# PSUM bank choice, weight load times and the start of a streaming-encoder layer on eight cores

**Profile.** How to read it: one execution, slowest core, us unless ns; L and a number is a source line. 1 busy time by engine, 2 the same in 40 slices (tenths; PEclk the granted TensorE clock), 3 DMA queues, 4 the chain that set the end, 5 groups by cost and what they waited for, 6 DMA issues and landing times.

```text
span 2764.1 us, 46882 instructions; the slowest of 8 cores (2722.7 to 2764.1 us)
## 1 busy us (share of the span) xinstructions
PE 2446.7 (89%) x11520; PEld 1129.9 (41%) x11520; DVE 1916.6 (69%) x3346; ACT 1722.0 (62%) x2329; POOL 1752.6 (63%) x1938
## 2 busy tenths in 40 slices
PE   1557676999999989999999999999999999999997
PEld 0223232444444444444444444444444444444443
DVE  1365554777868777786877778686777778686763
ACT  0286463675848576684857667584857658485751
POOL 2467455666666766666676766667676666666553
PEclk9779898999999999999999999999999999999998
DMA  9985987777685776767687686768677777867563
GB/s 186 176 211 140 207 179 179 254 215 216 207 236 182 215 229 215 217 213 230 189 218 236 192 243 211 212 198 239 199 207 237 220 215 212 228 183 221 186 183 132
DMA packets 399656, 571.23 MB, mean 207 GB/s; under 512 B 225312, under 2 KB 241696, under 8 KB 381984
## 3 DMA queue, kind: packets, MB, share of 16 engines
q1 hardware_dynamic: 391184, 546.73, 67.5%
q0 software_dynamic: 8208, 21.50, 5.3%
HBM read 434.42 MB, written 104.86 MB: 195 GB/s over the span
## 4 chain that ended last, share of the span: by engine, by line
PE 49%; DMA 16%; SPq 9%; POOL 8%; issue 8%; DVE 6%; ACT 3%; POOLq 0%; DVEq 0%; ACTq 0%
PE pb L482 6%; PE pb L568 6%; PE pb L533 6%; PE pb L554 6%; PE pb L561 6%; DMA rs<-wss 6%; PE pb L527 5%; PE pb L548 5%; SPq L1031 4%; DMA qkT<-qkr 4%; DMA wss<-rs 3%; PE pb L577 2%; SPq L431 2%; POOL rA L897 2%; POOL qkr L895 2%
## 5 line engine op out<-in xcount | busy, mean ns | idle before, releaser
L832 DVE TENSOR_TENSOR_SCAN ti<-av,carry,ta 128x512 f32<-128x512 f32 x128 | 256.7, 2005 | 213.1 <-POOL ta L948 213.0
L920 POOL TENSOR_TENSOR rB<-rA,ob 128x512 bf16<-128x512 f32 x128 | 163.7, 1279 | 297.4 <-DVE rA L801 253.0
L812 DVE SCALAR_TENSOR_TENSOR xc<-pb,dq,xc 128x511 f32<-128x511 f32 (+2 forms) x384 | 286.6, 746 | 39.6 <-ACT xc L633 9.7
L466 PE MATMUL pb<-rt,hT 128*128 128x512 bf16 x1024 | 230.7, 387 | 71.5 <-DMA hT<-hb 71.5
L482 PE MATMUL pb<-rt,hT 128*128 128x512 bf16 x1024 | 255.0, 394 | 41.3 <-DVE ob L837 41.3
L548 PE MATMUL pb<-hT,rs 128*128 128x512 bf16 x1024 | 262.0, 402 | 25.3 <-DMA rs<-wss 25.3
L561 PE MATMUL pb<-retT,rs 128*128 128x512 bf16 x1024 | 245.0, 383 | 20.2 <-DMA rs<-ws 12.1
L577 PE MATMUL pb<-rt,mrg 128*128 128x512 bf16 x1024 | 238.3, 387 | 23.7 <-DMA rt<-wt 11.7
L606 ACT CAST qkr<-rA 128x512 bf16<-128x512 f32 x64 | 39.5, 618 | 347.7 <-POOL rA L897 312.3
L554 PE MATMUL pb<-hT,rs 128*128 128x512 bf16 x1024 | 244.5, 382 | 5.9 <-ACT ta L645 5.9
L568 PE MATMUL pb<-lruT,rs 128*128 128x512 bf16 x1024 | 243.6, 381 | 5.9 <-DMA rs<-ws 4.5
(11 more groups left out here) (101 smaller groups left out, 5441.6 us busy)
## 6 DMA issues: line engine op xcount, KB each, us to landing
rs<-wss SPq DMA_DIRECT2D x720, 256.0 KB, 3.6
rt<-wts SPq DMA_DIRECT2D x120, 1024.0 KB, 7.5
xb<-x SPq DMA_DIRECT2D x64, 512.0 KB, 4.6
hscr<-xb SPq DMA_DIRECT2D x64, 512.0 KB, 3.5
ob<-hscr SPq DMA_DIRECT2D x64, 512.0 KB, 4.6
out<-ob SPq DMA_DIRECT2D x64, 512.0 KB, 10.6
rscr<-rB SPq DMA_DIRECT2D x128, 128.0 KB, 2.4
rs<-ws POOLq DMA_DIRECT2D x48, 256.0 KB, 5.8
```

The costliest lines, as they stand in the source:

```text
L466: i = e.matmul(to, hT[m % 3][:, kc, s * 128:(s + 1) * 128], w[:, kc * 512:(kc + 1) * 512], start=(kc == 0), stop=(kc == 7))
L812: e.scalar_tensor_tensor(xc[p][:, n:512], x[:, 0:512 - n], Q(w, c), xc[p][:, n:512], ALU.mult, ALU.add).then_inc(d_cv, 1)
L832: e.tensor_tensor_scan(ti[p][:], av[p][:], ta[p][:], carry[:, c:c + 1], ALU.mult, ALU.add).then_inc(d_sn, 1)
```

**Timings so far.**

| | before |
|---|---|
| time, median of 3 runs | 2775.94 us (2770.98 to 2972.7) |
| profiled execution: its own time | 2765.63 us |
| its span, slowest core (core 5) | 2764.1 us |
| spans of the 8 cores | 2722.7 to 2764.1 us |
| TensorE (matmul) busy | 2446.7 us, 89% |
| VectorE, ScalarE, GpSimd busy | 1916.6, 1722.0, 1752.6 us (69, 62, 63%) |
| moved by DMA | 571.23 MB, mean 207 GB/s |

**Computes.**

```python
# x (8, 8192, 1024) float32, DEPTH = 1
h = layer_norm(x, ln_in_g, ln_in_b)
q, k, v, g_ret, x_lru, g_lru, m_ret, m_lru = jnp.split(h @ w_in, offsets, axis=-1)
# widths 512, 512, then six of 1024
ret = chunk_retention(rotary(q), rotary(k), v)       # 4 heads, chunks of 64, carried state
ret_branch = (jax.nn.silu(g_ret) * head_group_norm(ret, ...)) @ w_ret_proj
xc = causal_depthwise_conv(x_lru, conv_w, conv_b)    # width 4
hl = rg_lru(xc, w_rg_a, b_rg_a, w_rg_x, b_rg_x, lru_lambda)   # gated linear recurrence
lru_branch = (jax.nn.silu(g_lru) * hl) @ w_lru_proj
merged = (jax.nn.sigmoid(m_ret + b0) * ret_branch + jax.nn.sigmoid(m_lru + b1) * lru_branch)
h = layer_norm(DEEPNORM_ALPHA * h + merged @ w_out, ln_out_g, ln_out_b)
```

**Modification.** It does four things. The entries of `HOLD_US` are replaced by larger ones. A 1 MB load of a weight that was used before is put at most 35 us (`T_AHEAD_US`) ahead of its first use in the plan. The input of iteration 0 is read into four tiles (`ob`) at once, each with a semaphore of its own, its normalized copy goes to parts of `mrg`, and the store to DRAM ("a_sv") is a step of its own; the constants are loaded by steps of the plan in place of one block, the last two ahead of iteration 2. The first casts are put at other times, and a cast or its store that reuses a slot is placed by the store before it and by its first use; iterations 0 and 1 are stretched in the plan by 1.5 and 1.2.

```diff
+PACE = {0: 1.5, 1: 1.2}
 
 
...
         self.put(self.now, *step)
-        self.now += us
+        self.now += us * self.pace
         return self.now
...
@@ -58,6 +62,24 @@
     p.put(at + 11.0, "a_b", m, s)
     p.put(at + 14.0, "a_c", m, s)
     p.put(at + 16.5, "a_t", m, s)
+    p.put(at + 16.6, "a_sv", m, s)
+
+
+def first_norm(p):
+
+    for n, step in enumerate((("x_ld", 0, 0), ("k_ld", 0, K_VEC), ("k_ld", 0, 0), ("x_ld", 0, 1), ("k_ld", 0, 1), ("x_ld", 0, 2),
+                              ("x_ld", 0, 3), ("r_ld", 0), ("k_ld", 0, K_SMALL))):
+        p.put(-40.0 + 0.1 * n, *step)
+    for n, at in ((K_MASK, 14.0), (4, 22.0), (5, 24.0)):
+        p.put(at, "k_ld", 0, n)
+    for s in range(NS):
+        at = -27.0 + 3.4 * s
+        p.put(at, "a_st", 0, s)
+        p.put(at + 3.5, "a_n", 0, s)
+        p.put(at + 6.5, "a_c", 0, s)
+        p.put(at + 8.0, "a_t", 0, s)
+        p.put(-6.0 + 2.5 * s, "a_b", 0, s)
+        p.put(-2.0 + 2.5 * s, "a_sv", 0, s)
 
...
     if cur:
-        p.put(t0 - 20.0, "r_ld", i)
+        if i:
+            p.put(t0 - 20.0, "r_ld", i)
         p.put(t0 + 12.0, "fix", i)
     if 0 <= i - 1 < nm:
...
-    for s in range(NS):
-        input_norm(p, 0, s, -60.0 + 12.0 * s)
+    first_norm(p)
     for i in range(nm + 1):
         t0 = p.now
+        p.pace = PACE.get(i, 1.0)
+        if i == min(2, nm):
+            p.put(t0 - 4.0, "k_ld", 0, 2)
+            p.put(t0 - 2.0, "k_ld", 0, 3)
         first_half(p, i, nm)
         for j in range(8):
             block(p, i, nm, j)
...
 SLOTS = {"t": N_T, "s": N_S}
+FIRST_CASTS = {"t": -26.0, "s": -7.0}
 
...
-    seen = set()
+    seen, kept = set(), {}
     for r, units in rings.items():
         for j, u in enumerate(units):
+            fresh = u[:2] not in seen
+            seen.add(u[:2])
             if j >= SLOTS[r]:
                 at = last[units[j - SLOTS[r]]][0] + ITEM_US + 0.05
-            elif j:
-                at = -50.0 + j + 4 * (r == "s")
+                if r == "t" and not fresh:
+                    at = max(at, first[u][0] - T_AHEAD_US)
+                if fresh:
+                    at = max(at, min(kept.get((r, j - SLOTS[r]), at) + 6.0, first[u][0] - 6.0))
             else:
-                at = -100.0 if r == "t" else -46.0
-            fresh = u[:2] not in seen
-            seen.add(u[:2])
+                at = FIRST_CASTS[r] + 0.1 * j
+                if r == "t" and j >= 2:
+                    at += 18.0
             p.put(at, "cast" if fresh else "load", r, j)
             if fresh:
-                p.put(first[u][0] + 0.5, "keep", r, j)
+                kept[r, j] = max(at + 0.5, min(first[u][0] + 0.5, at + 14.0))
+                p.put(kept[r, j], "keep", r, j)
     return p.order(), rings, {u: last[u][1] for u in last}, bank_table(p)
 
 
-HOLD_US = {"qk": 3.6, "v": 2.8, "y": 3.4, "xl": 6.0, "sc": 1.2, "kv": 2.2, "a": 1.6, "i": 2.4, "mr": 3.0, "g": 3.8, "o": 5.0,
-           "ml": 3.2, "gl": 3.4, "pr": 3.4, "pl": 3.4}
+HOLD_US = {"qk": 5.0, "v": 8.0, "y": 4.5, "xl": 7.6, "sc": 4.0, "kv": 3.5, "a": 2.6, "i": 2.6, "mr": 5.8, "g": 8.3, "o": 5.4,
...
+        def x_tile(a):
+
+            return ob[a] if a < NS else xb[a % 2]
+
+        def h_tile(a):
+
+            return mrg[:, 2 * a:2 * a + 2, :].rearrange("p a b -> p (a b)") if a < NS else hb[:]
+
+        def x_landed(a):
+            return (x0_in[a], 16) if a < NS else (x_in[a % 2], 16 * ((a - NS) // 2 + 1))
+
+        def h_saved(a):
+
...
+                    e.activation(x[:], x[:], AF.Identity, scale=lrs[p][:]).then_inc(a_n, 1)
+                elif k == "a_c" and m:
+                    a = m * 4 + t[2]
                     q.wait_ge(a_h, a + 1)
-                    q.wait_ge(a_hT[1 - p], 16 * ((a + 1) // 2))
-                    e.copy(hb[:], xb[p][:]).then_inc(a_hb, 1)
+                    q.wait_ge(a_hT[(a - 1) % 4], 16 * ((a - 1) // 4 + 1))
+                    e.copy(h_tile(a), x_tile(a)[:]).then_inc(a_hb, 1)
...
             for t in plan:
                 k, m = t[0], t[1]
...
                     a, p = m * 4 + s, s % 2
-                    q.wait_ge(x_in[p], 16 * (a // 2 + 1))
-                    e.bn_stats(lst[:, 0:6], xb[p][:, 0:512])
-                    e.bn_stats(lst[:, 6:12], xb[p][:, 512:1024]).then_inc(a_st, 1)
...
+                elif k == "a_c" and m == 0:
+                    a = t[2]
+                    q.wait_ge(k_ln[1], 16)
+                    q.wait_ge(a_n, a + 1)
+                    e.tensor_tensor(h_tile(a), x_tile(a)[:], lnib[:], ALU.add).then_inc(a_hb, 1)
+                    if a == 3:
...
                     slot_left(q, r, j)
+                    if r == "t" and j == 0:
+                        q.wait_ge(k_ln[1], 16)
+                    if r == "t" and j == 2:
+                        q.wait_ge(a_hT[3], 16)
                     e.dma_start(out=slot_of(r, j)[:], in_=(wt_d if r == "t" else ws_d)[u]).then_inc(w_cast[r][j % SLOTS[r]], 16)
                 elif k == "a_st":
...
-                        constants()
+                    a = m * 4 + t[2]
+                    if a >= NS + 2:
+                        q.wait_ge(*h_saved(a - 2))
+                        q.wait_ge(a_hb, a - 1)
+                    e.dma_start(out=x_tile(a)[:], in_=x_d[a * 128:(a + 1) * 128, :]).then_inc(x_landed(a)[0], 16)
+                elif k == "k_ld":
+                    n = t[2]
+                    if n < 6:
...
                 elif k == "a_t":
                     s = t[2]
-                    a, p = m * 4 + s, s % 2
-                    q.wait_ge(a_h, a + 1)
+                    a = m * 4 + s
                     q.wait_ge(a_hb, a + 1)
                     q.wait_ge(e_ml, 8 * (m - 2))
-                    e.dma_start_transpose(out=hT[m % 3][:, :, s * 128:(s + 1) * 128], in_=hb[:]).then_inc(a_hT[p], 16)
-                    e.dma_start(out=hscr_d[a * 128:(a + 1) * 128, :], in_=xb[p][:]).then_inc(a_sv[p], 16)
+                    e.dma_start_transpose(out=hT[m % 3][:, :, s * 128:(s + 1) * 128], in_=h_tile(a)).then_inc(a_hT[s], 16)
+                elif k == "a_sv":
+                    a = m * 4 + t[2]
+                    q.wait_ge(a_h, a + 1)
```

More of the change, by code:

```diff
@@ L27 @@
 NV = 10
+K_VEC, K_MASK, K_SMALL = 6, 7, 8
 Q_HBA, Q_HBX, Q_HBM0, Q_HBM1, Q_NHSP, Q_QSP, Q_W0, Q_W1, Q_W2, Q_W3, Q_CB, Q_T0, Q_T1 = range(13)
@@ L31 @@
 ITEM_US = 1.75
+T_AHEAD_US = 35.0
+PACE = {0: 1.5, 1: 1.2}
 class Plan:
@@ L39, in __init__ @@
         self.now = 0.0
+        self.pace = 1.0
     def put(self, at, *step):
@@ L231, in with_loads @@
         rings[u[0]].append(u)
-    seen = set()
+    seen, kept = set(), {}
     for r, units in rings.items():
         for j, u in enumerate(units):
+            fresh = u[:2] not in seen
+            seen.add(u[:2])
             if j >= SLOTS[r]:
                 at = last[units[j - SLOTS[r]]][0] + ITEM_US + 0.05
-            elif j:
-                at = -50.0 + j + 4 * (r == "s")
-            else:
-                at = -100.0 if r == "t" else -46.0
-            fresh = u[:2] not in seen
-            seen.add(u[:2])
+                if r == "t" and not fresh:
+                    at = max(at, first[u][0] - T_AHEAD_US)
+                if fresh:
+                    at = max(at, min(kept.get((r, j - SLOTS[r]), at) + 6.0, first[u][0] - 6.0))
+            else:
+                at = FIRST_CASTS[r] + 0.1 * j
+                if r == "t" and j >= 2:
+                    at += 18.0
             p.put(at, "cast" if fresh else "load", r, j)
             if fresh:
-                p.put(first[u][0] + 0.5, "keep", r, j)
+                kept[r, j] = max(at + 0.5, min(first[u][0] + 0.5, at + 14.0))
+                p.put(kept[r, j], "keep", r, j)
     return p.order(), rings, {u: last[u][1] for u in last}, bank_table(p)
-HOLD_US = {"qk": 3.6, "v": 2.8, "y": 3.4, "xl": 6.0, "sc": 1.2, "kv": 2.2, "a": 1.6, "i": 2.4, "mr": 3.0, "g": 3.8, "o": 5.0,
-           "ml": 3.2, "gl": 3.4, "pr": 3.4, "pl": 3.4}
+HOLD_US = {"qk": 5.0, "v": 8.0, "y": 4.5, "xl": 7.6, "sc": 4.0, "kv": 3.5, "a": 2.6, "i": 2.6, "mr": 5.8, "g": 8.3, "o": 5.4,
+           "ml": 6.7, "gl": 5.4, "pr": 6.3, "pl": 5.9}
 def bank_table(p):
@@ L365, in build_program @@
         x_in = [Sem("x_in%d" % i) for i in range(2)]
-        a_hT = [Sem("a_hT%d" % i) for i in range(2)]
+        x0_in = [Sem("x0_in%d" % i) for i in range(NS)]
+        a_hT = [Sem("a_hT%d" % i) for i in range(NS)]
         a_sv = [Sem("a_sv%d" % i) for i in range(2)]
+        a0_sv = [Sem("a0_sv%d" % i) for i in range(NS)]
         a_st, a_mv, a_h1, a_re, a_rs, a_n, a_h, a_hb = [Sem("a_" + n) for n in ("st", "mv", "h1", "re", "rs", "n", "h", "hb")]
@@ L431, in load @@
             e.dma_start(out=slot_of(r, j)[:], in_=(wts_d if r == "t" else wss_d)[u]).then_inc(w_in[r][j % SLOTS[r]], 16)
+        def x_tile(a):
[5 more added lines that the diff above has]
+        def h_saved(a):
+            return (a0_sv[a], 16) if a < NS else (a_sv[a % 2], 16 * ((a - NS) // 2 + 1))
         def Q(i, c):
@@ L463, in pe_program @@
```

(88 more changed lines are left out.)

**Predicted.** The prediction took TensorE to bound 560 to 2560 us (1907.7 of 2000 us busy), with DMA limiting the first 500 us. Waits 60 + mr speed 10 + start 30 = 100 us, 2776 - 100 = 2676 us, range 2625 to 2738.

**Outcome.** New time over old: 0.9753, so faster.

| | before | after |
|---|---|---|
| time, median of 4 runs | 2775.88 us (2770.98 to 2972.7) | 2708.86 us (2701.93 to 2714.13) |
| profiled execution: its own time | 2765.63 us | 2710.92 us |
| its span, slowest core | 2764.1 us | 2709.4 us |
| spans of the 8 cores | 2722.7 to 2764.1 us | 2667.6 to 2709.4 us |
| moved by DMA | 571.23 MB | 571.22 MB |

The changed kernel takes 0.9753 of the time before (95% interval 0.9735 to 0.9772), 67 us less. The two profiled executions differ by 54.7 us, as the one before was 10 us faster than its kernel's median; what follows splits up their difference.

A forecast was written before the change was run, and what follows sets the result against it.

The forecast's parts named there:

- the bank choice: 560 to 2560 us: longer hold entries spread products over PSUM banks, main part of the 60 us from waits.
- the new start: First 500 us: four input tiles read at once, casts behind them; first product some 45 us earlier, 30 us in all.
- Step one: 560 to 2560 us: longer holds cut PSUM bank waits of 36.3 and 29.4 us, within the 60 us counted.
- Step two: 560 to 2560 us: 1 MB loads kept back no longer delay small ones; mr's 25.3 us wait, within the 60 us.
- Step three: 560 to 2560 us: mr products run at 407 ns instead of 379, 22 us over 800; half comes back, 10 us.
- 60 + 10 = 70 us: 560 to 2560 us: 60 us from two thirds of 91.0 us of waits, 10 us from faster mr products.
- Step four: First 500 us: input read into four idle buffers and earlier casts bring the first product some 45 us forward, saving 30 us.
- the forecast's own warning: First 500 us: DMA share already 0.83, 415 us of work, no byte goes away, so at most 85 us can be saved.
- strongest way to no change: Bank waits move to other products, early stage stays DMA-bound: only some 35 us come, 2741 us; within 2% given 0.18.

**Why the prediction was right, and for partly wrong reasons.**

The forecast was 2676 us, in 2625 to 2738, faster by over 2% at 0.78. Measured: 2708.9 us, ratio 0.9753 (0.9735 to 0.9772), 67 us saved where 100 were forecast. The time lies in the range and the direction holds, but in part by luck: the bank choice, from which it expected most of the steady gain, and the new start, from which it expected 30 us, gave nothing that the runs can tell. The gain came from the later 1 MB loads, which it named in half a sentence.

**The main cause.** The gain comes from one condition in the plan: a 1 MB load of weights is issued at most 35 us ahead of its first use, and no longer as soon as its buffer is free. With this condition alone on the kernel before, the ratio was 0.9743 (0.9726 to 0.9761). With everything else of the change and without this condition it was 0.9973 (0.9936 to 1.0011), no difference. The mechanism is seen in the trace: before, in the iteration looked at, three 1 MB loads went out within 4 us, as three buffers came free together at the end of its first half. A 256 KB load issued in that stretch took 12.6 us to land, and the output stores landed in a median of 10.6 us. ScalarE had to wait for such a store before it could overwrite the buffer, 46.2 to 78.9 us in 2000 on each of the eight cores, and TensorE waited for a PSUM bank that ScalarE had yet to empty, then for a small load. With the lead a small load at the same place landed in 5.0 us, the store in a median of 3.3 us over the kernel, and these waits of ScalarE and TensorE, at that place, were gone.

The Trainium skill, page "DMA: Bandwidth & Descriptors", section "Queues, rings and completion order", says that SyncE owns one row of rings and that each DMA engine takes descriptors from a ring in order. By that, a small load issued behind 3 MB comes behind them, and the trace fits, with 12.6 us in the burst and 5.0 us at the same place without it. No run here separates this order in one queue from DMA engines that are simply full, with a share of 0.99 to 1.04 in that stretch.

**Step one, bank waits go because the table of holds spreads the choice: wrong.** The forecast took two thirds of 91.0 us of waits on the slowest core away; 65.7 us of them were bank waits, and it laid these to the table. The changed kernel with the old table of holds took 0.9737 of the time before (0.9699 to 0.9775), no slower than with the new. With the old table and with the new the mean of the eight cores is the same: the g product (the gate of the retention) waited 54.2 us for its bank before and 45.0 or 44.9 us after (45.5 with the lead alone, so this fall too came with the loads), and the second gate product of the recurrence 7.0 us before and not at all after (29.4 us before on the slowest core, which is not typical here). That bank was late for want of a landed output store: in the iteration looked at, the store took 12.9 us to land, and ScalarE sat idle 7.92 us for it before it could empty the bank. Where the new table freed the bank without the lead, the load of the next product, mr (a gate of the merge), took the time over: 55.5 us of waits on the core that had 29.4 + 25.3. And some of the waits did move: the output product waited 18.0 us in the mean where it had waited 3.2. A worth of the table too small to show, below 1 us an iteration, is not excluded: with the lead and the old start, iterations 3 to 14 took 154.3 us with the old table and 153.5 with the new.

**Step two, the small load no longer stands behind the big ones: right, and under-weighted.** mr waited 25.3 us before (23.2 in the mean of the cores) and not at all after.

**Step three, the clock: right, and mis-sized.** The forecast took half of 22 us of slow mr products, 10 us; all of it came back, as the mean of a matmul of mr went from 407 to 379 ns, and others had been slow as well. TensorE's clock fell to 1.2 GHz in the pause of each iteration on the slowest core, and stayed there for 3.4 or 6.8 us; in the one looked at, the pause lasted from 1296.9 to 1302.1 us with one product in it, and the clock fell at 1300.6 us. Time lost to the lower clock from 560 to 2560 us, summed from the clock record as (1 - share) times length, went from 35.8 to 6.8 us on the slowest core and from 22.2 to 2.6 us in the mean of the eight. Counted only while TensorE worked, it is 19.6 and 2.5 us in the mean. So the steady iterations, 3.7 us shorter in the mean (157.3 to 153.7), split into about 2.0 us of waits (a mean of 87.7 to 63.0 us in those 2000) and 1.3 us of clock; the rest is not assigned. Twelve of them make 44 us where the forecast had 60 + 10 = 70 us: it took too many of the waits away and too little of the clock.

The Trainium skill, page "TensorE: Matmul & The Clock Gate", section "A second HAM failure mode: psum-queue depth-cycling", reports a kernel whose matmuls have a median of 379 ns, the figure at full clock, while drops of the clock between groups cost throughput. The trace agrees: the median of mr was 379 ns before too, and only its mean of 407 ns gave the drops away.

**Step four, the new start brings 30 us: wrong.** The first product did come earlier, by 22.5 us in the mean (54.3 to 31.8 us) where 45 was forecast, but this was worth nothing in the end. The kernel before with the lead and the new table, but with the old start, took 0.9709 (0.9681 to 0.9737), so the new start brought no gain over it. The trace shows the lead of the first product shrinking: on the slowest core the first pair of recurrence gate products starts at 125.8 us and not at 147.6, but the second already at 147.6 us against 157.3, and iteration 1 at 227.0 against 236.2. What lies before is a stretch with the DMA engines full; 50 to 100 us in the changed kernel, third number from the end the clock, then the DMA share:

```profile
50.00:100.00 50.00, 12.48 (x40) 4.47 (x40) 5.08 (x8) 0.00 (x0) 10.46 (x16) 0.65 1.07 215
```

TensorE works 12.5 of 50 us there, while six casts of 512 KB originals, three of 2 MB ones and the stores of rows and weights are under way; the chain of waits has 37.45 us in one of the small casts. Putting six stores out of the way of the transposes left a wait of 28.2 us where it had been 28.9. So the forecast's own warning, that no byte goes away and the DMA share is 0.83 in the first 500 us, was the stronger argument, and the 30 us should have been close to none. That full DMA engines are what bounds this stretch is argued from the share and from that failed try, not shown by a run with fewer bytes.

Iteration 2 then lasts 187.5 us with the new start and 174 to 175 us with the old one, so the lead over the old start, 4 to 6 us at its beginning, turns into a loss. One part of it is known: the new rule for casts put those of the two output weights later, and the output products waited 22.5 us for them. With just these two casts back at their old place the wait was 11.1 us and iteration 2 took 183.7 us. The other 9 us or so were not tracked down.

**Against the other side.** The forecast's strongest way to no change had the bank waits moving to other products and the early stage bound by DMA, 2741 us. The first happened in part (the output product's 3.2 us became 18.0), and the second fits the traces without being shown. The kernel was faster all the same because the loads, which the forecast had counted as a side effect, carried the gain.

**What to carry to other kernels.**

When several buffers of a ring come free together, loads issued at once are a burst, and everything urgent that shares the queue pays for it: give large prefetches a planned lead and let small loads and stores go first. Two waits that follow one another on the critical engine and hang on the same burst are one wait: here the removal of the first alone gained nothing, and removing the burst took both. Read the waits on more than the slowest core before giving them a price, since its 29.4 us for one bank were 7.0 us in the mean of the eight. A product whose mean duration is above its median was here the sign of clock drops after a pause, and removing the pause returned those too.

**What the runs showed of the hardware.**

How long a transfer took to land followed what had been issued just before it. On the slowest core before, from 560 to 2560 us, the median of a 256 KB load was 3.4 us with no 1 MB load issued in the 8 us before it and 13.2 us with three (36 loads); of a 512 KB store it was 5.4 us and 13.3 us. In the changed kernel no small load had three such loads before it, and the medians were 3.5 us with none, 6.7 us with one and 9.8 us with two.

Before the change, the slowest core had 3.4 or 6.8 us at 1.2 GHz once in each of the twelve iterations between 560 and 2560 us, at a pause of 4.6 us in the mean with one product in it. In the changed kernel the eight cores together had 12 such drops, of 3.4 us each. Eleven of them followed a single pause of 2.0 to 2.8 us and one a pause of 1.95 us; the 242 pauses of 1.0 to 1.5 us were followed by none. With all eight cores at work and TensorE busy for 1927.2 of 2000 us on the slowest, the mean granted clock was 1.00.
